# A mixture-of-experts stage: gathered rows on a longer ring, shorter candidate lists, and a third of the dots on GpSimd

## The chip, the cores and the metric

The kernel runs on one core of a Trainium2 chip. The metric is the device time of one launch in microseconds. The engines are TensorE (PE, weight loads PEld), VectorE (DVE), ScalarE (ACT), GpSimd (POOL) and SyncE (SP, which only issues DMAs); they run at the same time and meet through semaphores.

## What is computed

Two layers of a transformer-like backbone over 512 latent and 256 context tokens. Each layer mixes tokens in four ways (attention, two recurrent scans, neighbourhood attention) and then runs a product-key expert layer, "PEER". The change touches only that layer:

```python
u = LN(h) * (1 + scale2) + shift2
# 8 heads; each query half is scored against 128 keys and keeps its 16 best
# the 16 x 16 sums of the two halves' best give 16 experts a head: 128 a token
w = softmax(best sums)              # over the 16 of one head
y = sum over 128 experts e of  gelu(dot(U[e], u)) * w[e] * V[e]
h = LN(alpha * h + gate2 * y) * g + b
```

There are 16384 experts, each with a row `U[e]` and a row `V[e]` of 1024 floats.

## The kernel before

Tokens go in tiles of 128, one token a partition. A token's experts are found by **routing** (`route_step`, 33 steps a tile, all on VectorE): 16 searches of the 16 best of 128 scores (`route_search`), one pass that forms the 256 candidate sums of each head (`route_pair`), 8 searches in those (`route_best`), then the unpacking of the positions (`route_gaps`, six passes of `route_extract`, `route_finish`). Queries and scores come from TensorE (`route_query`, L2358).

The expert sum of a tile is made in 128 **rows**, row k being the k-th expert of each of the 128 tokens. `gather_row` (L2296) is an indirect DMA issued by GpSimd: 128 table rows, U and V together, 8 KB a partition, 1 MB in all, into one place of a ring. For each row VectorE makes the dots (`dot`, L3302, a multiply with a sum), ScalarE the gelu, the product with the gate and a 64-wide diagonal (`weight`, L3203, L3205, L3210), and TensorE adds the weighted V into PSUM (`weigh`, L3090), after which the place is free (`pe_used`).

The stage that changes is layer 0's, `blend_stage`. Four of its six tiles are gathered (512 rows, the loop over `step`), two are computed densely over all experts: 128 **blocks** of 128 experts each, U and V blocks loaded by SP, dots and sums by TensorE (L3156, L3167). The dense tiles need their gates as a table token by expert, so while the gathered rows run, VectorE makes two one-hot matrices a token (`pick`, L3374 and L3375), TensorE multiplies them (`form`, L3145), ScalarE copies the result into a staging area (`evict`, L3256) and SP stores it, 2 MB at a time (`store_gates`, L3000). Rows 0 to 285 (`DENSE_FROM`) are weighed on TensorE; from row 286 on TensorE works on the blocks and VectorE adds the rows itself (`add`, L3328).

The order on each engine is written out by hand: at each `step` every engine first does its part of that row and then whatever a table (`ROUTE_FROM`, `FORM_AT`, `post_at`, `blocks_at`) puts there. An engine does its list in order, so a wait holds up all behind it. The ring has seven places up to row 147 (`NARROW_AT`); from there on it has four, because the other three hold the staging area and the one-hot matrices, and later the blocks' loads. The gather of a row waits for the last user of its place:

```python
if before[n] < DENSE_FROM:
    pool.wait_ge(pe_used, before[n] + 1)
```

Layer 1's stage, `peer_stage`, gathers all four of its tiles over a ring of eight and is touched only through the routing helpers.

## Time and profile before

| | us |
|---|---|
| median of three timed runs | 5538.56 (5513.87 to 5558.14) |
| the profiled execution | 5565.62 |
| its span, first to last instruction | 5563.8 |
| blend_stage, rows 0 to 23 | 1117 to 1190 |
| blend_stage, rows 24 to 285 | 1190 to 2107.7 |
| blend_stage, dense blocks | 2107.7 to 3145 |
| blend_stage, the rest of it | 3145 to 3206 |
| peer_stage (layer 1) | 4236 to 5564 |

Times within the profile count from its first instruction. Over the whole span TensorE is busy for 4352.9 us (78%), VectorE 3699.5 (66%), ScalarE 1640.8 (29%), GpSimd 1603.1 (29%). These are averages over stages with different limits, so they are read by stretch: what an engine does in 1190 to 2107.7 us says nothing of the blocks behind it.

### The profile page before, as it was taken

To read this page: it belongs to the slowest core of one execution; us is meant where nothing else is said; L and a number is where in the kernel's file an instruction comes from. 1 tells how busy PE (TensorE), PEld (TensorE's weight loads), DVE (VectorE), ACT (ScalarE), POOL (GpSimd) and SP (SyncE) were. 2 spreads that over 40 slices of the span, in tenths; PEclk is the share of its full clock that TensorE was granted. 3 is DMA by queue.
4 is the path that set the end of the run, shared out by engine and by line. 5 is a ranking of instruction groups with operands and counts; after the bars stand their busy time and mean duration, and the time that the engine had idled before them with its cause. 6 is when DMAs were issued, how large, how long until landed. Compare 5 with 4: busy or idle time off the path is not lost. (4 is left out here: it accounts for less than half of the span.)

```text
span 5563.8 us, 86340 instructions
## 1 busy us (share of the span) xinstructions
PE 4352.9 (78%) x32668; PEld 2492.3 (45%) x32668; DVE 3699.5 (66%) x8000; ACT 1640.8 (29%) x4627; POOL 1603.1 (29%) x1647
## 2 busy tenths in 40 slices
PE   7998788867777758999899588797877767667666
PEld 3455488423344326656565345466764313122111
DVE  1675576778888955855555747655767876867644
ACT  2333322133334331111111123332223334333333
POOL 0330043043333432222222203201312444444432
PEclk9997899977787678999999789866988978777666
DMA  7776443499978888999999867602346999999998
GB/s 261 241 219 243 172 126 110 143 406 338 351 276 309 289 333 332 344 379 362 383 378 376 325 206 256 194 18 84 121 146 243 408 421 421 421 420 419 418 421 351
DMA packets 455330, 1622.84 MB, mean 292 GB/s; under 512 B 96920, under 2 KB 235848, under 8 KB 319048
## 3 DMA queue, kind: packets, MB, share of 16 engines
q0 software_dynamic: 163968, 1119.06, 51.6%
q1 hardware_dynamic: 270520, 472.51, 24.1%
q10 hardware_dynamic: 20432, 25.76, 1.4%
q8 instruction: 263, 4.31, 0.3%
q14 instruction: 147, 1.20, 0.1%
HBM read 1511.18 MB, written 109.72 MB: 291 GB/s over the span
## 5 line engine op out<-in xcount | busy, mean ns | idle before, releaser
L2669 PE MATMUL pe_ps<-pe_ring,lent 64*64 64x512 f32 x3584 | 666.5, 834 | 340.5 <-ACT lent L2730 339.5
L2296 POOL DMA_INDIRECT bl_ring<-in_peer_uv,ro_slot x399 | 488.1, 1223 | 1095.1 <-DVE lent L3328 602.7
L2783 DVE SCALAR_TENSOR_TENSOR pe_ring<-pe_ring,ro_tb 128x1024 f32<-128x1024 f32 x448 | 547.9, 1226 | 317.4 <-DMA pe_ring<-in_peer_uv,ro_slot 310.5
L2296 POOL DMA_INDIRECT pe_ring<-in_peer_uv,ro_slot x448 | 496.1, 1107 | 633.0 <-PE pe_ps L2669 609.9
L3302 DVE SCALAR_TENSOR_TENSOR bl_ring<-bl_ring,ro_tb 128x1024 f32<-128x1024 f32 x399 | 487.2, 1224 | 167.5 <-DMA bl_ring<-in_peer_uv,ro_slot 162.5
L3156 PE MATMUL bl_ps<-bl_pairT,bl_ring 128*128 128x256 f32 x2048 | 501.9, 402 | 64.4 <-DMA bl_ring<-in_dense_u 64.3
L3156 PEld LDWEIGHTS bl_ps<-bl_pairT,bl_ring 128*128 128x128 f32 x2048 | 411.6, 203 | 185.9 <-DMA bl_ring<-in_dense_u 86.5
L2669 PEld LDWEIGHTS pe_ps<-pe_ring,lent 64*64 64x64 f32 x3584 | 119.1, 164 | 832.0 <-ACT lent L2730 812.8
L3090 PE MATMUL bl_ps<-bl_ring,lent 64*64 64x512 f32 x1840 | 338.4, 820 | 195.3 <-ACT lent L3210 193.3
L3167 PE MATMUL bl_ps<-bl_ring,bl_small 128*128 128x512 f32 x1024 | 463.2, 595 | 8.2 <-DVE bl_small L3406 6.9
L2296 POOL DMA_INDIRECT first_place<-in_peer_uv,ro_slot x177 | 216.0, 1220 | 739.1 <-POOLq L128 303.6
L3203 ACT ACTIVATE bl_wts<-bl_raw 128x1 f32<-128x1 f32 x512 | 103.0, 201 | 814.9 <-DVE bl_ring L3302 635.8
L2724 ACT ACTIVATE pe_wts<-pe_raw 128x1 f32<-128x1 f32 x512 | 103.5, 202 | 748.2 <-DVE pe_ring L2783 653.7
L1049 PE MATMUL pp_ps<-pp_opening 128*128 128x439 f32 (+2 forms) x864 | 313.6, 522 | 12.9 <-issue 11.6
L1581 POOL TENSOR_TENSOR ch_m<-ch_at,ch_joins 128x256 f32<-128x256 f32 x288 | 206.1, 752 | 332.6 <-DVE ch_at L1868 332.6
L1049 PE MATMUL pp_ps<-peer_wq 128*128 128x384 f32 (+6 forms) x864 | 285.9, 491 | 12.6 <-issue 12.0
L3167 PEld LDWEIGHTS bl_ps<-bl_ring,bl_small 128*128 128x128 f32 x1024 | 193.8, 191 | 204.9 <-issue 190.7
L3406 DVE TENSOR_TENSOR bl_small<-bl_small,bl_ring 128x256 f32<-128x256 f32 x128 | 54.5, 425 | 329.4 <-ACT bl_small L3263 295.7
L1049 PEld LDWEIGHTS pp_ps<-pp_opening 128*128 128x128 f32 x864 | 166.4, 194 | 152.0 <-issue 102.0
L3090 PEld LDWEIGHTS bl_ps<-bl_ring,lent 64*64 64x64 f32 x1840 | 59.1, 162 | 375.9 <-ACT lent L3210 359.5
L3263 ACT ACTIVATE bl_small<-bl_ps 128x256 f32<-128x256 f32 x128 | 49.1, 383 | 590.6 <-PE bl_ps L3156 590.6
L1049 PEld LDWEIGHTS pp_ps<-peer_wq 128*128 128x128 f32 x864 | 161.6, 198 | 130.4 <-issue 88.2
(496 smaller groups left out, 8064.2 us busy)
## 6 DMA issues: line engine op xcount, KB each, us to landing
bl_ring<-in_dense_u SPq DMA_DIRECT2D x128, 512.0 KB, 8.6
bl_ring<-in_dense_v SPq DMA_DIRECT2D x128, 512.0 KB, 8.6
at_aw<-in_w_ada SPq DMA_DIRECT2D x10, 4096.0 KB, 13.6
peer_wq<-in_peer_wq SPq DMA_DIRECT2D x16, 1024.0 KB, 7.4
gate_dram<-bl_ring SPq DMA_DIRECT2D x8, 2048.0 KB, 11.6
bl_ring<-gate_dram SPq DMA_DIRECT2D x32, 512.0 KB, 12.8
pp_opening<-in_w_in SPq DMA_DIRECT2D x9, 1756.0 KB, 8.7
peer_wq<-in_w_in SPq DMA_DIRECT2D x9, 1756.0 KB, 11.6
```

Source lines behind the costliest of these rows:

```text
L1049: mm = pe.matmul(ps[:, RING_AT + r % 4, lo:hi], uT[:, k, i * P:(i + 1) * P], w[places[load]][:, k, lo:hi], start=(k == 0), stop=(k == KT - 1))
L1581: pool.tensor_tensor(by_pair(m[k][c % 2][:, lev]), by_pair(at[k][:]), over_pairs(joins[:, lev]), ALU.mult).then_inc(m_ready, 1)
L2296: return pool.indirect_dma_start(dst, None, table, bass.IndirectOffsetOnAxis(ap=index, axis=0))
L2669: mm = pe.matmul(ps[to, y_bank(p) + c, :], diag[rows, n % DIAGS, :], ring_row(n)[rows, D + c * 512:D + (c + 1) * 512], start=(k == 0), sto ...
L2724: act.activation(wts[p % 2][:, col], raw[p % 2][:, col], ACT.Gelu).then_inc(gelu_done, 1)
L2783: v.scalar_tensor_tensor(row, row, 1.0, tb[p % 2][:], ALU.mult, ALU.mult, accum_out=raw[p % 2][:, k:k + 1]).then_inc(dots_done, 1)
L3090: mm = pe.matmul(ps[to, y_bank(p) + c, :], diag[rows, n % DIAGS, :], ring_row(n)[rows, D + c * 512:D + (c + 1) * 512], start=(k == 0), sto ...
L3156: mm = pe.matmul(ps[:, 2 + k % 2, 0:2 * P], du[k % 2][:, kt, :], pairT[:, kt, :], start=(kt == 0), stop=(kt == KT - 1))
L3167: mm = pe.matmul(ps[:, 4 + 2 * d + c, :], act_out[k % 2][:, d * P:(d + 1) * P], dv[k % 2][:, c * 512:(c + 1) * 512], start=(k == 0), stop= ...
L3203: act.activation(wts[:, col], raw[:, col], ACT.Gelu).then_inc(gelu_done, 1)
L3302: v.scalar_tensor_tensor(row, row, 1.0, tb[p % 2][:], ALU.mult, ALU.mult, accum_out=raw[:, k:k + 1]).then_inc(dots_done, 1)
L3406: v.tensor_tensor(by_group(act_out[k % 2]), by_group(act_out[k % 2]), dg[n % 2][:, :, k % BLOCKS_A_LOAD, :], ALU.mult).then_inc(mult_done, 1)
```

## The change

Five edits, all in the expert layer.

- **Candidates.** Of the 256 sums of a head only 112 are formed: four first-half choices with all 16 second-half ones, and twelve with four. `route_best` searches 112 instead of 256 values; `route_gaps` takes five more small instructions to turn positions into pairs. This holds for both layers.
- **Staging moved.** The staging area lies in `lent` (where y, gate, g and bb of the post-norm are), the one-hot matrices in z. So the second tile's post-norm is put off from step 259 to step 300, its sum is copied out of PSUM at step 286 (`keep_sum`), and gate, g and bb are loaded again. Forms go in batches of 2 tokens, one batch each step, instead of 4 tokens every 1.5 or 2.4 steps.
- **Ring of seven** up to row 286 instead of row 146.
- **Blocks five steps later:** steps 291 to 503 instead of 286 to 498, and their first loads go out after row 285 is weighed and row 286 added.
- **Products on GpSimd:** 87 of the dots of rows 24 to 285, every third, leave VectorE. GpSimd multiplies the row (`products`, 128x1024) right behind the gather of the fifth row after it, and ScalarE adds the products up (a Copy with a sum, 128x1024) at the head of its `weight`.

```diff
+CAND_ROWS = ((0, 4, TOPK), (4, TOPK, 4))
+CAND_AT = (0, 4 * TOPK)
+CANDS = 4 * TOPK + 4 * (TOPK - 4)
...
+    for n, (first, last, wide) in enumerate(CAND_ROWS):
+        rows, at = last - first, CAND_AT[n]
+        ins = v.tensor_tensor(b["pairs"][:, hs, at:at + rows * wide].rearrange("p h (k n) -> p h k n", k=rows),
+                              halves[:, :, 0, first:last].unsqueeze(3).to_broadcast([P, nh, rows, wide]),
+                              halves[:, :, 1, 0:wide].unsqueeze(2).to_broadcast([P, nh, rows, wide]), ALU.add)
+    link(ins)
...
-    top16(v, link, b["cand"][:, h].rearrange("p a b -> p (a b)"), b["sc2"][:], b["best"][:, h, :], b["pos"][:, h, :])
+    top16(v, link, b["pairs"][:, h, 0:CANDS], b["sc2"][:, 0:CANDS], b["best"][:, h, :], b["pos"][:, h, :])
...
-ROUTE_FROM = {1: 52, 2: 104, 3: 150, 4: 198, 5: 300}
+ROUTE_FROM = {1: 52, 2: 102, 3: 152, 4: 200, 5: 300}
 RING_EARLY, RING_LATE = 7, 4
-NARROW_AT = 21 * RING_EARLY
-DENSE_FROM, DENSE_TO = 286, 498
+DENSE_FROM = 286
+NARROW_AT = 41 * RING_EARLY
+BLOCKS_FROM, BLOCKS_TO = 291, 503
 GROUP = 32
 GROUPS = 2 * P // GROUP
-BATCH = 4
+BATCH = 2
 BATCHES = 2 * P // BATCH
-FORM_AT = [152 + 3 * f // 2 for f in range(BATCHES // 2)] + [203 + 12 * f // 5 for f in range(BATCHES // 2)]
+FORM_AT = [147 + f for f in range(BATCHES // 2)] + [217 + f for f in range(BATCHES // 2)]
 BLOCKS_A_LOAD = 4
-PICKS_AT = (ROUTE_FROM[2] + 3 + ROUTE_STEPS, FORM_AT[BATCHES // 2] - 4)
+PICKS_AT = (ROUTE_FROM[2] + 3 + ROUTE_STEPS, FORM_AT[BATCHES // 2] - 3)
+KEEP_AT = DENSE_FROM
+POOL_DOTS = [n for n in range(24, DENSE_FROM) if n % 3 == 1]
+POOL_BEHIND = 5
...
-    blocks_at = {DENSE_FROM + (DENSE_TO - DENSE_FROM) * k // PK: k for k in range(PK)}
+    blocks_at = {BLOCKS_FROM + (BLOCKS_TO - BLOCKS_FROM) * k // PK: k for k in range(PK)}
...
-    post_at = {0: SLOTS + 3, 1: 2 * SLOTS + 3, 2: 3 * SLOTS + 3, 3: DENSE_TO + 4, 4: DENSE_TO + 11}
-    gate_loads = [1 + (1 if i >= CTX_TILES else 0) for i in post_tile]
+    post_at = {0: SLOTS + 3, 1: 300, 2: 3 * SLOTS + 3, 3: BLOCKS_TO + 3, 4: BLOCKS_TO + 10}
+    gate_loads = [1, 2, 3, 3, 3, 3]
...
-        staging = shared[:, 0:PK * GROUP].rearrange("p (i t) -> p i t", t=GROUP)
-        picks = shared[:, PK * GROUP:PK * GROUP + 4 * BATCH * PK].rearrange("p (w u t i) -> p w u t i", w=2, u=2, t=BATCH)
+        staging = lent.rearrange("p a n -> p (a n)")[:, D:5 * D].rearrange("p (i t) -> p i t", t=GROUP)
+        firsts, seconds = [z[:, n * 2 * BATCH * PK:(n + 1) * 2 * BATCH * PK].rearrange("p (u t i) -> p u t i", u=2, t=BATCH) for n in range(2)]
...
+                def products(n):
+
+                    row = ring_row(n)[:, 0:D]
+                    row_here(pool, n)
+                    pool.tensor_tensor(row, row, tb[n // SLOTS % 2][:], ALU.mult).then_inc(products_done, 1)
...
                     gather_row(pool, t["peer_uv"], ring_row(n), slot[p % 2][:, k:k + 1]).then_inc(row_in[place_of[n]], 16)
+                    if n - POOL_BEHIND in POOL_DOTS:
+                        products(n - POOL_BEHIND)
...
                     if step == FORM_AT[-1] + 4:
                         sp.wait_ge(gates_out, 16 * GROUPS)
-                        sp.wait_ge(formed, BATCHES)
+                        load_residual(1)
+                        load_gate(1)
+                        load_norm()
+                    if step == DENSE_FROM + 1:
+                        sp.wait_ge(pe_used, DENSE_FROM)
+                        sp.wait_ge(summed, 1)
                         load_u(0)
...
-                    if step in form_at:
-                        form(form_at[step])
+                    if step - 1 in form_at:
+                        form(form_at[step - 1])
...
-                    act.wait_ge(dots_done, n + 1)
+                    if n in POOL_DOTS:
+                        row = ring_row(n)[:, 0:D]
+                        act.wait_ge(products_done, dots_on_pool(n + 1))
+                        act.activation(row, row, ACT.Copy, accum_out=raw[:, col]).then_inc(dots_summed, 1)
+                        act.wait_ge(dots_summed, dots_on_pool(n + 1))
+                    else:
+                        act.wait_ge(dots_done, dots_on_vector(n + 1))
...
-                    if f % (GROUP // BATCH) == 0 and f:
+                    if f == 0:
+                        act.wait_ge(z_ready, 1)
+                    elif f % (GROUP // BATCH) == 0:
                         act.wait_ge(gates_out, 16 * (f // (GROUP // BATCH)))
...
-                    if step - 2 in form_at:
-                        evict(form_at[step - 2])
+                    if step - 3 in form_at:
+                        evict(form_at[step - 3])
...
+                def keep_sum():
+
+                    v.wait_ge(pe_used, 2 * SLOTS)
+                    v.wait_ge(formed, BATCHES)
+                    halves(z, 1, lambda out, x, rows, at: v.tensor_copy(out, x)).then_inc(banks_free, 1)
...
-                    dot(step)
+                    if step not in POOL_DOTS:
+                        dot(step)
+                    if step == KEEP_AT:
+                        keep_sum()
```

GpSimd's list where the third group of seven rows ends (rows 21 to 38): before, gathers alone, a place of the ring each (`first_place` is place 0, `bl_ring` the others):

```order
L2296 DMA first_place<-in_peer_uv,ro_slot 128x2048
L2296 DMA bl_ring<-in_peer_uv,ro_slot 128x2048 x6
L2296 DMA first_place<-in_peer_uv,ro_slot 128x2048
L2296 DMA bl_ring<-in_peer_uv,ro_slot 128x2048 x6
L2296 DMA first_place<-in_peer_uv,ro_slot 128x2048
```

and now, from row 28 on:

```order
L2296 DMA first_place<-in_peer_uv,ro_slot 128x2048
L2296 DMA bl_ring<-in_peer_uv,ro_slot 128x2048 x2
L2979 TENSOR_TENSOR bl_ring<-bl_ring,ro_tb 128x1024
L2296 DMA bl_ring<-in_peer_uv,ro_slot 128x2048 x3
L2979 TENSOR_TENSOR first_place<-first_place,ro_tb 128x1024
L2296 DMA bl_ring<-in_peer_uv,ro_slot 128x2048
```

Behind every third gather stands a product: the first is row 25's, behind the gather of row 30; the second is row 28's, behind the gather of row 33.

ScalarE's list in the same stretch, before (three instructions a row):

```order
L3203 ACTIVATE bl_wts<-bl_raw 128x1
L3205 ACTIVATE bl_wts<-bl_wts,ro_gates 128x1
L3210 ACTIVATE lent<-c_eye,bl_wts 128x64
L3203 ACTIVATE bl_wts<-bl_raw 128x1
L3205 ACTIVATE bl_wts<-bl_wts,ro_gates 128x1
L3210 ACTIVATE lent<-c_eye,bl_wts 128x64
```

and now, later in it, where forms run (L3313 is the copy into the staging area, 2 tokens):

```order
L3313 ACTIVATE lent<-bl_ps 128x2x128
L3254 ACTIVATE bl_ring,bl_raw<-bl_ring 128x1024
L3258 ACTIVATE bl_wts<-bl_raw 128x1
L3260 ACTIVATE bl_wts<-bl_wts,ro_gates 128x1
L3265 ACTIVATE lent<-c_eye,bl_wts 128x64
L3313 ACTIVATE lent<-bl_ps 128x2x128
```

The sum of a product (L3254) stands ahead of that row's three instructions, and a staging copy behind each row's.

## Rows read from the trace of the kernel before

**Rows 1.** Busy time of each engine by stretch, with clock, DMA share, GB/s.

```profile
1190.00:1575.00 385.00, 265.29 (x1597) 106.90 (x1594) 330.03 (x816) 136.44 (x419) 144.30 (x121) 0.70 0.92 347
1575.00:2107.70 532.70, 376.58 (x2208) 191.18 (x2207) 408.21 (x1035) 197.96 (x506) 197.33 (x138) 0.74 0.84 310
2107.70:3145.00 1037.30, 963.15 (x3368) 639.45 (x3368) 631.37 (x997) 160.15 (x571) 241.52 (x212) 0.96 0.95 364
3145.00:3206.00 61.00, 0.00 (x0) 0.00 (x0) 55.85 (x73) 11.42 (x34) 15.31 (x12) 0.54 0.66 239
4236.00:5564.00 1328.00, 911.10 (x5200) 283.43 (x5200) 913.53 (x1916) 482.62 (x1607) 569.42 (x511) 0.75 0.99 411
```

**Rows 2.** Instructions in order of time, one step: start, us, engine, line.

```profile
1472.31 1.09 PE L3090 MATMUL bl_ps<-first_place,lent 64*64 64x512 f32 x8 [1.90 <-ACT lent L3210]
...
1473.07 1.23 DVE L3302 SCALAR_TENSOR_TENSOR bl_ring<-bl_ring,ro_tb 128x1024 f32<-128x1024 f32 x1
1473.71 1.41 POOL L2296 DMA_INDIRECT first_place<-in_peer_uv,ro_slot  x1 [1.58 <-PE bl_ps L3090]
...
1474.34 0.20 ACT L3203 ACTIVATE bl_wts<-bl_raw 128x1 f32<-128x1 f32 x1 [2.08 <-DVE bl_ring L3302]
...
1474.90 0.35 ACT L3210 ACTIVATE lent<-c_eye,bl_wts 128x64 f32<-128x64 f32 x1
...
1475.30 1.99 PE L3090 MATMUL bl_ps<-bl_ring,lent 64*64 64x512 f32 x8 [1.90 <-ACT lent L3210]
...
1476.06 1.23 DVE L3302 SCALAR_TENSOR_TENSOR bl_ring<-bl_ring,ro_tb 128x1024 f32<-128x1024 f32 x1
...
1477.59 0.95 POOL L2296 DMA_INDIRECT bl_ring<-in_peer_uv,ro_slot  x1 [2.48 <-PE bl_ps L3090]
```

**Rows 3.** The same stretches, matrix products of L3090 (weigh, eight records a row).

```profile
1190.00:1575.00 385.00, 188.59 (x980) 0.70 0.92 347
1575.00:2107.70 532.70, 208.37 (x1120) 0.74 0.84 310
```

**Rows 4.** The same for L2358 (queries, sixteen records each).

```profile
1190.00:1575.00 385.00, 67.28 (x526) 0.70 0.92 347
```

**Rows 5.** The same for L3145 (forms, two records each), second stretch.

```profile
1575.00:2107.70 532.70, 104.02 (x512) 0.74 0.84 310
```

**Rows 6.** GpSimd's only product, line L1581: ns min/median/max.

```profile
L1581 POOL TENSOR_TENSOR ch_m<-ch_at,ch_joins x288: 712/726/926, 696.0 to 4095.7; 128x256 f32<-128x256 f32 x144
```

**Rows 7.** GpSimd's memsets, groups of instructions: busy us, mean ns.

```profile
L1572 POOL MEMSET ch_st<- 128x256 f32 x4 | 1.1, 311 | 498.1 <-POOLq L128 498.1
...
L3529 POOL MEMSET const-float32-0.0<- 128x1 f32 x1 | 0.1, 98 | 0.2 <-issue 0.2
```

**Rows 8.** ScalarE's 128x1024 pass with a sum, line L198.

```profile
L198 ACT ACTIVATE ro_sc<-mx_z,ro_mv x2: 1148/1148/1148, 1029.5 to 4176.8; 128x1024 f32<-128x1024 f32 x2
L198 ACT ACTIVATION_READ_ACCUMULATOR ro_sc<-mx_z,ro_mv x2: 186/186/186, 1030.6 to 4177.8; 128x1 f32 x2
```

**Rows 9.** A VectorE product with both inputs in SBUF, line L1898.

```profile
L1898 DVE TENSOR_TENSOR ch_xs<-ch_eye,ch_m x48: 417/419/1009, 697.9 to 4097.6; 128x256 f32<-128x256 f32 x48
```

**Rows 10.** Store of the gates, line L3000: who waited, landing.

```profile
  ACT bl_ring L3256: 18.0, 4
...
DMA to landing us min/median/max: 7.3/11.6/13.6
```

**Rows 11.** The page, DMA issues: KB each, us to landing.

```profile
bl_ring<-in_dense_u SPq DMA_DIRECT2D x128, 512.0 KB, 8.6
```

**Rows 12.** VectorE between 1190 and 2108 us, groups of instructions: busy, mean ns.

```profile
L3374 DVE TENSOR_SCALAR bl_ring<-bl_small 128x128 f32<-128x128 f32 x256 | 71.6, 349 | 1.6 <-DVE ro_tb L2436 0.3
...
L3375 DVE TENSOR_TENSOR bl_ring<-bl_small 128x512 f32<-128x512 f32 x64 | 43.9, 686 | 0.0
...
L2301 DVE MAX8 ro_top<-ro_sc 128x8 f32<-128x128 f32 x71 | 20.7, 291 | 18.7 <-ACT ro_sc L2410 18.7
...
L2301 DVE MAX8 ro_best<-ro_sc 128x8 f32<-128x256 f32 x36 | 15.3, 424 | 0.0
```

More of the change, by code:

```diff
@@ L2467, in route_gaps @@
     v.tensor_tensor(best[:, hs], best[:, hs], r8[:, 0, hs].unsqueeze(2).to_broadcast([P, hs.stop - hs.start, TOPK]), ALU.subtract).then_inc(gap_ready, 1)
-    for x, (op, by) in enumerate(((ALU.logical_shift_right, 4), (ALU.bitwise_and, 15))):
-        link(v.tensor_scalar(half[:, hs], pos[:, hs], by, None, op))
-        link(v.tensor_copy(posf[:, x, hs], half[:, hs]))
+    first, second, spare = posf[:, 0, hs], posf[:, 1, hs], b["i1"][:, hs]
+    for x, by in ((first, 4), (second, 2)):
+        link(v.tensor_scalar(half[:, hs], pos[:, hs], by, None, ALU.logical_shift_right))
+        link(v.tensor_copy(x, half[:, hs]))
+    link(v.scalar_tensor_tensor(first, second, -12.0, first, ALU.add, ALU.max))
+    link(v.tensor_copy(second, pos[:, hs]))
+    link(v.tensor_scalar(spare, first, -4.0, -48.0, ALU.mult, ALU.add))
+    link(v.scalar_tensor_tensor(spare, first, -16.0, spare, ALU.mult, ALU.max))
+    link(v.tensor_tensor(second, second, spare, ALU.add))
     link(v.tensor_copy(b["topf"][:, 2 * hs.start:2 * hs.stop], b["topi"][:, 2 * hs.start:2 * hs.stop]))
@@ L3053, in _ @@
                         load_gates(1)
-                    if step == 2 * SLOTS + 13:
+                    if step == post_at[1] + 8:
                         store(1)
@@ L3144, in form @@
                     for n in range(BATCH):
-                        mm = pe.matmul(ps[:, 2 + f % 2, n * PK:(n + 1) * PK], picks[:, 0, f % 2, n], picks[:, 1, f % 2, n], start=True, stop=True)
+                        mm = pe.matmul(ps[:, 2 + f % 2, n * PK:(n + 1) * PK], firsts[:, f % 2, n], seconds[:, f % 2, n], start=True, stop=True)
                     mm.then_inc(formed, 1)
@@ L3182, in _ @@
                         routing(*job)
-                    if step == DENSE_FROM - 1:
+                    if step == BLOCKS_FROM - 1:
                         dots(0)
@@ L3339, in post @@
                             link(v.tensor_tensor(scaled.rearrange("p (c n) -> p c n", c=2), ps[:, 4 + 2 * p:6 + 2 * p, :], gate.rearrange("p (c n) -> p c n", c=2), ALU.mult))
-                        elif i < 2:
-                            v.wait_ge(pe_used, SLOTS * (i + 1))
-                            v.wait_ge(tr_done, 4 if i == 0 else 6)
-                            last = halves(y, p, lambda out, x, rows, at: v.tensor_tensor(out, x, gate[rows, at], ALU.mult))
-                            if i == 1:
-                                v.sem_inc(banks_free, 1)
-                            link(last)
+                        elif i == 0:
+                            v.wait_ge(pe_used, SLOTS)
+                            v.wait_ge(tr_done, 4)
+                            link(halves(y, p, lambda out, x, rows, at: v.tensor_tensor(out, x, gate[rows, at], ALU.mult)))
+                        elif i == 1:
+                            v.wait_ge(banks_free, 2)
+                            link(v.tensor_tensor(z, z, gate, ALU.mult))
                         else:
@@ L3429, in _ @@
                 add(N - 1)
-                for i in (4, 5):
+                for i in (3, 4, 5):
                     for part in range(6):
```

65 lines of the change are left out of this document (38 added, 27 removed).

## Prediction

> **What bounds the kernel now.** I read the stretches first, then one step in order of time, then the groups of the instructions that the change adds. Behind row 285 the dense blocks keep TensorE busy for 963 of 1037 us [rows 1]: nothing in the change touches their work. `peer_stage` moves 411 GB/s at a DMA share of 0.99, 1328 us for 512 rows or 2.59 us a row [rows 1]: shorter candidate lists only shorten VectorE's list there, which is covered by the DMA. So the time is decided in rows 24 to 285. Their first part, with the ring of seven, runs 385 us for 980/8 = 122.5 rows, 3.14 us a row; the second, with the ring of four and the forms, 532.7 us for 140 rows, 3.81 us a row [rows 3]. Neither is at the DMA's rate (347 and 310 GB/s). VectorE is busy for 330 of 385 us in the first part; in the second for 408 of 532.7, and there the four places are short [rows 1]. A search step shows the pattern: from dot to dot 2.99 us, of which the dot takes 1.27 (1473.07 to the gelu that waits for it, 1474.34) and the search 1.72 [rows 2].
>
> So both cures aim at something real: more places, less on VectorE. The question is what a row waits for once they are there.
>
> **A loop through GpSimd.** A product of row n stands behind the gather of row n + 5 in GpSimd's list. That gather goes to a place of the ring of seven that row n - 2 had, so it waits until TensorE has weighed row n - 2. ScalarE takes rows in order, so row n's weights, and all behind them, wait for the product. The rows n + 1 and n + 2 come from VectorE and are ready by then; but the next product, of row n + 3, waits for row n + 1 to be weighed. Three rows thus cannot take less than one round of: gather, product, sum, weights, weigh of row n, weigh of row n + 1. Worked out:
>
> From the end of a weigh to the gather 0.30 us (1477.29 to 1477.59) [rows 2].
>
> The gather takes 144.30/121 = 1.19 us in the first part, 197.33/138 = 1.43 in the second [rows 1]. An undisturbed one takes 0.95; the one that starts inside a dot at 1473.71 takes 1.41 and ends 0.82 behind the dot's end [rows 2].
>
> GpSimd's product: only a 128x256 one is in the trace: 726 ns [rows 6]. With 98 ns fixed, GpSimd's shortest instruction, 1024 columns take 4 x 0.628 + 0.098 = 2.61 us; with 311 ns fixed (a whole 256-wide memset) 1.97; with nothing fixed 2.90 [rows 6, 7]. I take 2.61, the row of the same operation with the smallest fixed part that GpSimd shows. It may wait for VectorE as the gather does, whose mean is 0.24 and 0.48 over the undisturbed one; I take these.
>
> To ScalarE 0.04, as from a dot to its gelu [rows 2]; the sum over 1024 columns 1.148 + 0.186 = 1.33 us [rows 8]; 0.04 for its own wait; gelu to diagonal 1474.34 to 1475.25, 0.91; to TensorE 0.05 [rows 2].
>
> The weighs of row n and of row n + 1 take 188.59/122.5 = 1.54 us each in the first part, 208.37/140 = 1.49 in the second [rows 3]. Single ones take 1.09 and 1.99 us [rows 2], 1.8 times apart, as the two levels of TensorE's clock are (2.4 and 1.2 GHz); the granted clock was 0.70 and 0.74 in the mean [rows 1], and as TensorE's work per us hardly changes, I keep the means.
>
> That is 6.71 + 2 x 1.54 = 9.79 us for three rows in the first part and 7.19 + 2 x 1.49 = 10.17 in the second. Of TensorE's other work only what stands between weigh n and weigh n + 1 lengthens the round, a third of it; the rest fits into the 6.7 us in which TensorE waits. The queries are 67.28 us [rows 4], so a third is 22 in the first part and, as there are two tiles in each, 22 again in the second; the forms 104.02 [rows 5], so 35.
>
> First part: 122.5/3 = 40.8 rounds, 399 + 22 = 421 us, against 385. Second: 46.7 rounds, 475 + 22 + 35 = 532 us, against 532.7. The ring of seven does remove its old wait (four places for a row that has to land, be dotted and weighed), and the new round costs the same.
>
> The Trainium skill, GPSIMD Engine Reference, section 3.1, gives 4497 ns for a GpSimd `tensor_tensor` of 2048 floats; half of that, an estimate of 2.25 us, would make the 87 rounds 32 us shorter, and the forecast 5586. No run here shows that size.
>
> **The other parts.**
>
> VectorE's dots: 87 x 1.27 = 110 us leave VectorE. They no longer set the pace where the round is longer than VectorE's list: a search row then has 2/3 x 1.27 + 1.72 = 2.57 us against 3.3 to 3.4. Where routing and forms meet (rows 155 to 187 and 203 to 235) a row's picks are added, 2 x (71.6 + 43.9)/256 = 0.90 [rows 12]: 3.5, and while a product runs a dot is held up. Both limits lie together there; I add 0.2 us for each of the 66 rows, 13 us (0 to 30).
>
> Candidates: an instruction over 256 values takes 424 ns, over 128 291 [rows 12], so 112 save 0.15 each and 0.75 a head, 6 us a tile, less some 1.2 for the five small ones in `route_gaps`. In rows 24 to 285 and in the blocks it is covered (by the round, by TensorE); ahead of `peer_stage`'s first gathers little of it lies on the path: -2 us. If VectorE set the pace everywhere, it would be worth 25.
>
> Stores of the gates: a store lands after 11.6 us, and the copy that starts the next group waits for it on ScalarE. Before, copies came every 1.5 or 2.4 rows, 6 to 9 us apart, and this cost 18.0 us in four waits [rows 10]. Now a copy follows every row, 3.8 us apart: 7.8 us at six of the seven borders (six rows without forms lie at the other), 47 in all, with all weights queued behind. Rows that have landed and products already made win a part back; I take 28 (0 to 47).
>
> Post-norm and copy: the second tile's post-norm goes from the gathered rows into the blocks, where VectorE is busy for 61% [rows 1]: nothing. The copy at step 286 waits for the last form, whose picks VectorE made six steps ahead; the dots behind it, and the adds for which the blocks' loads wait, are not late by it.
>
> Blocks' start: the first loads now wait for the last store (11.6 us) and for row 286, and then land after 8.6 [rows 10, 11]; the first block, which came at once at 2107.7, comes some 18 us after the last weigh. In return five rows fewer are left behind the last block, in the 61 us in which VectorE is busy for 56 [rows 1], at 2.6 us (a dot and an add): -13. Sum +5.
>
> **Sum.** 421 + 532 + 13 + 28 = 994 us for what took 917.7, so +76; with +5 and -2 it is +79. Against the profiled execution's 5565.6 that gives 5645; the median of the timed runs lies 27 us below that execution, so I forecast 5538.6 + 79 = **5618 us**. Changes within 1% (5483 to 5594) are about what these runs, 44 us apart, can't tell from none.
>
> **Bounds.** Product 1.97 to 2.90: -56 to +25 us. Its wait for VectorE none to a whole dot of 1.2: -32 to +73. Weighs all at 2.4 or all at 1.2 GHz: -74 to +83; stores -28 to +19. Some of these will offset each other: 5555 to 5690 for this case by itself.
>
> **The rivals.**
>
> Even: the change gives back what it takes. The product at its lower end and hardly any wait for VectorE take 88 us off: 5530. TensorE's clock alone could do nearly the same. For it: the only product in the trace is of 256 columns. Against: it needs two terms at their ends at once. Chance 0.30 that it ends within 1%.
>
> Faster: the round is not the limit, the ring of seven and the lighter VectorE are. Then the first part comes near the DMA's 2.59 us a row, say 2.65: 325 us; the second is VectorE's at about 3.3 (3.5 where routing and forms meet, less elsewhere), 462, and 28 for the stores: 815, so -103, and with +3 about 5440. It decides where three rows take less than 3 x 2.59 = 7.8 us: with weighs of 1.5, product and wait would have to be under 0.9 us together, which is less than a third of what rows 6 and 7 give. For it: a link of the round may overlap with another where I add them up. Chance 0.22.
>
> Shut out: VectorE and GpSimd keep each other waiting: a VectorE product with both inputs in SBUF takes 417 ns and up to 1009 in the stage where GpSimd multiplies beside it [rows 9], so 0.59 of the other's 0.73. Scaled to 2.61 a dot could lose up to 2.1 us, and the product a whole dot. The product's wait at its upper end is +73, and in the 66 rows where VectorE is full 22 dots lose half of the 2.1 each, +23. That is +96 on the forecast, 5714; it decides against the forecast from a mean wait of about 0.7 us on. Chance 0.10. The Trainium skill, SBUF — State Buffer, section "Who interferes with whom", has this as a rule: a VectorE instruction with two SBUF inputs and a GpSimd instruction that reads SBUF exclude each other, and the later one fully blocks. By that rule the dots taken off VectorE are in part paid back there; the trace agrees for the 256-wide products, 417 against 1009 ns.
>
> **Chances.** The forecast, slower by over 1%, 0.38; even 0.30; faster 0.22; shut out 0.10. Slower by over 1% is the first and the last, 0.48. The range from 5440 to 5700 leaves out the lower half of "faster" (0.11) and the upper end of "shut out" (0.07).
>
> **What would show it.** In the changed kernel's profile: GpSimd's product at 2.6 us; GpSimd idle ahead of gathers until a weigh, ScalarE idle until GpSimd's product, about 9.8 and 10.2 us from product to product; VectorE busy for clearly less than 330 of the first part, and that part no shorter than 385; GB/s below 347 there; waits of some 8 us for the gates' store; the first block some 18 us behind the last weigh. I am wrong if the products take under 1 us, if ScalarE waits for VectorE rather than GpSimd, or if rows come every 2.6 us; wrong in size if weighs run at another clock than before.

## The result, and the profile after

The changed kernel takes 5590.41 us in the median of four runs (5580.83 to 5620.20), the kernel before beside it 5527.47 us. The ratio is 1.0122 with a 95% interval of 1.0088 to 1.0156: 67 us slower (49 to 86); the medians alone lie 63 us apart. The forecast was 79 us slower, 5618 us with a range of 5440 to 5700. That the change costs more than 1% is likely but not certain: the interval reaches a little below.

The profiled execution took 5598.83 us (span 5596.8). Busy time by stretch, first the rows 24 to 146, then the rows 147 to 285, the wait for the first block, the blocks, the mixing of layer 1, and `peer_stage` (columns as in [rows 1]):

```profile
1191.00:1620.50 429.50, 265.81 (x1595) 114.93 (x1595) 309.02 (x757) 178.79 (x498) 251.65 (x164) 0.74 0.87 314
1620.50:2157.80 537.30, 359.01 (x2214) 184.54 (x2207) 425.48 (x1006) 250.11 (x664) 281.94 (x184) 0.82 0.85 302
2157.80:2176.20 18.40, 0.02 (x3) 0.00 (x0) 16.52 (x23) 4.75 (x11) 4.10 (x3) 0.59 0.97 356
2176.20:3208.00 1031.80, 952.10 (x3353) 637.14 (x3354) 620.81 (x995) 157.85 (x564) 242.83 (x210) 0.95 0.95 366
3238.00:4269.40 1031.40, 821.55 (x9296) 584.42 (x9296) 653.09 (x1496) 303.20 (x675) 200.88 (x310) 0.86 0.45 144
4269.40:5597.00 1327.60, 914.72 (x5200) 274.70 (x5200) 892.90 (x1946) 483.61 (x1608) 561.37 (x512) 0.75 0.99 411
```

The same stretches of the kernel before, where [rows 1] have other ends:

```profile
1190.00:1576.00 386.00, 266.29 (x1607) 107.33 (x1603) 330.09 (x817) 136.44 (x419) 144.30 (x121) 0.70 0.92 347
1576.00:2107.70 531.70, 375.58 (x2202) 190.74 (x2196) 408.15 (x1035) 197.96 (x506) 197.33 (x138) 0.74 0.84 310
3182.00:4234.60 1052.60, 851.33 (x9296) 604.38 (x9296) 649.32 (x1483) 300.34 (x672) 199.61 (x309) 0.83 0.44 141
```

| us | before | after | |
|---|---|---|---|
| rows 24 to 146 | 386.0 | 429.5 | +43.5 |
| rows 147 to 285 | 531.7 | 537.3 | +5.6 |
| last weigh to first block | 0 | 18.4 | +18.4 |
| from the last block's dots to the last gather | 44.6 | 30.4 | -14.2 |
| mixing of layer 1 | 1052.6 | 1031.4 | -21.2 |

The last line is no effect of the change. Those are the same 9296 matrix products, and the stretch took 1003 to 1053 us over the 14 profiles of this study, at granted clocks of 0.83 to 0.88. Parts of `blend_stage` are therefore compared by stretch below, and whole kernels by their medians. "Rows 24 to 146" is always the time from the end of the weigh of row 23 to that of row 146.

**What ends the waits.** In rows 24 to 146, where ScalarE waited 195 us for VectorE's dots before, it now waits for GpSimd. Before (us in total, times, longest):

```profile
ACT bl_wts L3203 <- DVE bl_ring L3302: 174.3, 87, 10.7
...
ACT bl_wts L3203 <- DVE first_place L3302: 20.8, 11, 3.3
```

and after:

```profile
POOL bl_ring L2296 <- PE bl_ps L3139: 143.8, 71, 6.6
ACT bl_ring L3254 <- POOL bl_ring L2979: 134.2, 35, 9.2
...
ACT bl_wts L3258 <- DVE bl_ring L3359: 40.9, 23, 6.7
...
ACT first_place L3254 <- POOL first_place L2979: 24.4, 6, 5.8
```

One round there, in order of time (start, us), from the product of row 28 to that of row 31:

```profile
1202.55 2.35 POOL L2979 TENSOR_TENSOR first_place<-first_place,ro_tb 128x1024 f32<-128x1024 f32 x1
...
1204.93 1.06 ACT L3254 ACTIVATE first_place<-first_place 128x1024 f32<-128x1024 f32 x1 [5.36 <-POOL first_place L2979]
...
1207.08 1.98 PE L3139 MATMUL bl_ps<-first_place,lent 64*64 64x512 f32 x8 [4.41 <-ACT lent L3265]
...
1208.83 3.64 PE L3139 MATMUL bl_ps<-bl_ring,lent 64*64 64x512 f32 x16
...
1209.36 0.95 POOL L2296 DMA_INDIRECT first_place<-in_peer_uv,ro_slot  x1 [2.52 <-PE bl_ps L3139]
...
1211.07 1.73 POOL L2296 DMA_INDIRECT bl_ring<-in_peer_uv,ro_slot  x1 [0.75 <-PE bl_ps L3139]
...
1212.81 2.36 POOL L2979 TENSOR_TENSOR bl_ring<-bl_ring,ro_tb 128x1024 f32<-128x1024 f32 x1
...
1213.73 2.52 DVE L3359 SCALAR_TENSOR_TENSOR bl_ring<-bl_ring,ro_tb 128x1024 f32<-128x1024 f32 x1
1215.20 1.06 ACT L3254 ACTIVATE bl_ring<-bl_ring 128x1024 f32<-128x1024 f32 x1 [6.58 <-POOL bl_ring L2979]
```

The round takes 10.26 us: product, sum, weights, the weighs of rows 28 and 29 (the sixteen records at 1208.83 are rows 29 and 30), and only then the gather of row 36 and, behind it, the next product. Over the 40 rounds of the first part the median is 9.91 us, the mean 10.49. The row of 1213.73 shows something else: a dot that starts inside a product takes 2.52 us instead of 1.22 and ends 1.1 us behind the product.

In rows 147 to 285 the waits are mixed; the last row is the store of the gates:

```profile
ACT bl_wts L3258 <- DVE bl_ring L3359: 118.6, 55, 5.7
DVE lent L3441 <- PE bl_ps L3194: 85.7, 40, 11.4
ACT bl_ring L3254 <- POOL bl_ring L2979: 71.1, 36, 4.9
ACT lent L3313 <- DMA gate_dram<-lent: 38.8, 6, 8.2
```

There the picks, which were hardly spoken of in the prediction, are held as the dot was. GpSimd's product, then VectorE, in one step near 1730 us:

```profile
1730.31 2.36 POOL L2979 TENSOR_TENSOR first_place<-first_place,ro_tb 128x1024 f32<-128x1024 f32 x1
...
1730.45 0.28 DVE L2304 MAX8 ro_best<-ro_sc 128x8 f32<-128x112 f32 x1
...
1730.85 0.27 DVE L2305 FIND_INDEX8 ro_pos<-ro_best,ro_sc 128x8 uint32<-128x112 f32 x1
1731.15 1.87 DVE L3441 TENSOR_SCALAR lent<-bl_small 128x128 f32<-128x128 f32 x2
```

The search runs beside the product at full speed; the two picks, 0.60 us together elsewhere, last until the product has ended. The lines of product, pick and dot by themselves (ns min/median/max):

```profile
L2979 POOL TENSOR_TENSOR bl_ring<-bl_ring,ro_tb x74: 2347/2362/3692, 1193.0 to 2147.9; 128x1024 f32<-128x1024 f32 x74
...
L3441 DVE TENSOR_SCALAR lent<-bl_small x256: 332/344/3164, 1610.2 to 2140.0; 128x128 f32<-128x128 f32 x128
...
L3359 DVE SCALAR_TENSOR_TENSOR bl_ring<-bl_ring,ro_tb x340: 1209/1220/3780, 1125.8 to 3241.3; 128x1024 f32<-128x1024 f32 x170
```

38 of 256 picks are held, 74 us in all over their usual 0.345, and 15 of the 24 dots that meet a product, 24 us, all of these in rows 24 to 146. Before, none was. The two kinds are not all that is held. Instructions of routing and of the post-norm meet a product now and then, such as the one that unpacks positions (128x128, 0.23 us elsewhere):

```profile
L2480 DVE TENSOR_SCALAR ro_half<-ro_pos x28: 173/219/2982, 1079.9 to 5176.6; 128x128 uint32<-128x128 uint32 x16, 128x32 uint32<-128x32 uint32 x8, 128x64 uint32<-128x64 uint32 x4
```

Such other instructions lose 14 us in rows 24 to 146 and 11 us in rows 147 to 285. A product can be held as well: the longest takes 3692 ns.

### The profile page after: what moved, and what is told of

It reads as the page before. It is cut to its first block and busy times, and to the rows that moved or that the text cites. A ratio compares the mean times of both kernels' runs of the same rounds, so it can differ in the third digit from the quotient of the medians.

```text
span 5596.8 us, 86734 instructions
## 1 busy us (share of the span) xinstructions
PE 4307.9 (77%) x32668; PEld 2466.8 (44%) x32668; DVE 3673.6 (66%) x7975; ACT 1737.5 (31%) x4865; POOL 1787.5 (32%) x1734
## 5 line engine op out<-in xcount | busy, mean ns | idle before, releaser
L3359 DVE SCALAR_TENSOR_TENSOR bl_ring<-bl_ring,ro_tb 128x1024 f32<-128x1024 f32 x340 | 437.3, 1288 | 105.2 <-DMA bl_ring<-in_peer_uv,ro_slot 101.8
L2296 POOL DMA_INDIRECT first_place<-in_peer_uv,ro_slot x162 | 184.5, 1139 | 691.2 <-POOLq L128 306.5
L1581 POOL TENSOR_TENSOR ch_m<-ch_at,ch_joins 128x256 f32<-128x256 f32 x288 | 207.7, 759 | 326.1 <-DVE ch_at L1868 326.1
L1049 PE MATMUL pp_ps<-peer_wq 128*128 128x384 f32 (+6 forms) x864 | 283.1, 487 | 12.3 <-issue 12.0
```

Source lines behind the costliest of these rows:

```text
L1049: mm = pe.matmul(ps[:, RING_AT + r % 4, lo:hi], uT[:, k, i * P:(i + 1) * P], w[places[load]][:, k, lo:hi], start=(k == 0), stop=(k == KT - 1))
L1581: pool.tensor_tensor(by_pair(m[k][c % 2][:, lev]), by_pair(at[k][:]), over_pairs(joins[:, lev]), ALU.mult).then_inc(m_ready, 1)
L2296: return pool.indirect_dma_start(dst, None, table, bass.IndirectOffsetOnAxis(ap=index, axis=0))
L3359: v.scalar_tensor_tensor(row, row, 1.0, tb[p % 2][:], ALU.mult, ALU.mult, accum_out=raw[:, k:k + 1]).then_inc(dots_done, 1)
```

## The experiments

Two theories were set against each other: the **round** (three rows cannot be faster than one loop through GpSimd, ScalarE and TensorE), and the **exclusion** (a product of GpSimd and an instruction of VectorE keep each other out). No kernel here leaves out or changes part of the output's computation. The ratio is to the kernel before, timed beside the run. The three columns on the right come from one profile a kernel. In the five kernels without products in rows 147 to 285 (e1, e4, e5, e6, e8; e10 and e11 have their forms elsewhere) that part took 493 to 495 us; e2 and e4, which do the same in rows 24 to 146, differ by 10 us there. All times are us; "24-146" and "147-285" are the two parts, "block" is the wait from the last weigh to the first block.

| | median | ratio to before | 24-146 | 147-285 | block |
|---|---|---|---|---|---|
| before | | | 386 | 531 | 0 |
| changed | 5590 | 1.0122 [1.0088, 1.0156] | 429 | 537 | 18 |
| e1 no products | 5482 | 0.9931 [0.9901, 0.9962] | 366 | 494 | 26 |
| e2 behind four | 5577 | 1.0104 [1.0039, 1.0168] | 398 | 549 | 26 |
| e3 behind three | 5566 | 1.0082 [1.0051, 1.0114] | 389 | 552 | 26 |
| e4 first part only | 5512 | 0.9946 [0.9910, 0.9982] | 388 | 493 | 27 |
| e5 idle products | 5505 | 0.9969 [0.9941, 0.9997] | 402 | 495 | 26 |
| e6 idle memsets | 5494 | 0.9928 [0.9897, 0.9959] | 370 | 494 | 27 |
| e7 candidates alone | 5490 | 0.9941 [0.9909, 0.9974] | 375 | 521 | 0 |
| e8 behind dot, first part | 5477 | 0.9915 [0.9880, 0.9950] | 368 | 493 | 26 |
| e9 behind dot, all | 5504 | 0.9931 [0.9895, 0.9967] | 367 | 515 | 28 |
| e10 rest at borders | 5468 | 0.9882 [0.9844, 0.9919] | 367 | 483 | 27 |
| e11 loads first | 5475 | 0.9889 [0.9849, 0.9929] | 368 | 484 | 11 |
| e12 behind six | 5775 | 1.0438 [1.0369, 1.0507] | 520 | 658 | 12 |

**e1, no products.**

```diff
-POOL_DOTS = [n for n in range(24, DENSE_FROM) if n % 3 == 1]
+POOL_DOTS = []
...
```

> The changed kernel with an empty list of products: VectorE makes all dots again, ScalarE adds nothing up; ring of seven, 112 sums, staging and blocks stay as changed. Round theory (three rows cannot be faster than one round of gather, product, sum, weights and two weighs through GpSimd, ScalarE and TensorE): the loop is gone, VectorE's list sets the pace. Rows 24 to 146, which took 427 us with products, come back to the 382 us of the kernel before or a little under, 370 to 382; rows 147 to 285 go from 539 to 490 to 520, as a row with search, picks and dot has some 3.9 us of VectorE's work; 5590 less 70 to 105 is 5485 to 5520. Rival, the loss lies in what came along (one form a step, the stores of the gates, seven places): no more than 20 us come back, 5570 to 5590. Rival, the products do relieve VectorE and without them it is worse: above 5600.

Both parts come back and more, 63 and 43 us: the products alone make the change a loss. What is left of the change is faster than the kernel before. The rival that the loss lies in what came along is out, and so is the rival that it is worse without them.

**e2 and e3, the distance of the product.**

```diff
-POOL_BEHIND = 5
+POOL_BEHIND = 4        (e3: 3)
```

> One number changed: a product stands behind the gather of the fourth row after its own, not the fifth. That gather waits for the weigh of row n - 3, which is the last row with a product, so a round loses one weigh and what TensorE does between two weighs. Round theory: 0.30 + 1.14 + 2.36 + 0.03 + 1.28 + 0.91 + 0.05 + 1.72 = 7.8 us for three rows instead of 10.5 in the mean, and VectorE or the DMA become the limit at 2.7 to 2.9 us a row: rows 24 to 146 in 330 to 360 us instead of 427. In rows 147 to 285 VectorE's list with searches, picks and products in its way is the limit, 500 to 535 instead of 539. Total 5460 to 5510. Exclusion theory (what costs is that VectorE's dots and GpSimd's products keep each other waiting): as many products of the same length, so both parts within 15 us of the changed kernel, 5575 to 5605.

> The same number at three. The gather ahead of the product then waits for the weigh of row n - 4, so the round spans six rows and is no limit any more; but a product may stand on GpSimd until its row has landed (6 to 7 us behind its gather) and hold up the next gather. Round theory: rows 24 to 146 no longer than with four, 330 to 360 us, or up to 380 if the wait for landing shows as GpSimd idle ahead of products; total 5460 to 5520. Exclusion theory: within 15 us of the changed kernel, 5575 to 5605.

Half a hit. The first part gets 31 and 40 us shorter, and ScalarE's wait for GpSimd there falls from 159 us (134.2 + 24.4) to 22 in e3, so the round did cost. The two waits that are left in e3:

```profile
ACT bl_ring L3254 <- POOL bl_ring L2979: 13.9, 6, 2.8
...
ACT first_place L3254 <- POOL first_place L2979: 8.1, 3, 3.0
```

But 398 and 389 are far from 330 to 360, and with 10 us between e2 and e4 the two can't be told apart: with the loop out of the way something else holds the rows. The second part is not shorter at all. There a product of e2 lies ready for 3.1 us (median) before ScalarE takes it, and ScalarE waits 244 us for VectorE's dots, where it waited 140 in the changed kernel (118.6 above, and 21.0 for the first place):

```profile
ACT bl_wts L3258 <- DVE bl_ring L3359: 211.7, 68, 5.8
...
ACT bl_wts L3258 <- DVE first_place L3359: 32.7, 11, 4.4
```

The round theory alone doesn't carry. In e2, 27 dots of the first part are held inside products, 49 us; in e3 20, 33 us. In the second part picks and dots together lose 91 us in e2 and 76 in e3, beside 74 in the changed kernel.

**e4, products in the first part only**, behind the fourth gather.

```diff
+POOL_DOTS = [n for n in range(24, 147) if n % 3 == 1]
```

> Products behind the fourth gather, but only for the rows 25 to 145; from row 147 on VectorE makes all dots. It tells the two parts apart. Round theory alone: the second part's round at four would be short, so products there help VectorE, and taking them out costs: rows 147 to 285 some 10 to 30 us longer than with four throughout. Exclusion theory for the second part (a pick or dot of VectorE that starts inside a product stands until its end, 38 picks and 24 dots in the changed kernel, about 100 us lost): taking them out costs nothing or gains up to 30 us, rows 147 to 285 in 490 to 515 us. First part as with four throughout.

The second part takes 493 us without products and 549 with them (e2): the second prediction is the exclusion's, and it holds. By itself this shows that products cost 56 us there with the loop short, not through what; e9 tells that. The first part took 388 us, not e2's 398.

**e5 and e6, idle work on GpSimd.** VectorE makes all dots as in e1; GpSimd works beside it for nobody. In both runs the load of a residual waits until step 120, because the idle work writes where it lands.

```diff
+IDLE_WORK = [n for n in range(24, 110) if n % 3 == 1]
...
+    pool.tensor_tensor(z, ring_row(n)[:, D:2 * D], tb[n // SLOTS % 2][:], ALU.mult).then_inc(products_done, 1)
```

and in e6 in its place

```diff
+    pool.memset(z, 0.0).then_inc(products_done, 1)
+    pool.wait_ge(products_done, 2 * IDLE_WORK.index(n) + 1)
+    pool.memset(z, 0.0).then_inc(products_done, 1)
```

> As e1 (VectorE makes all dots), but GpSimd multiplies as well: behind the gather of the fifth row after rows 25, 28, to 109 (29 rows) a 128x1024 product of the row's V half with the tile's tokens, into memory that is not used then. Nobody waits for it but the load of a residual that is needed later; the output does not change. e1 took 366 us for rows 24 to 146. Exclusion theory (a dot of VectorE and a GpSimd product keep each other out of SBUF, and the later one stands until the other ends): a dot every 3 us meets nearly every product and loses 1 to 2 us, so 29 to 58 us more: 395 to 424 us. Round theory alone (a product costs only because weights wait for it): no more than the gathers being 2.4 us later, which seven places cover: 366 to 375.

> As e5, with two GpSimd memsets over 128x1024 each in place of each idle product: GpSimd is held for about as long, writes as much, but reads nothing from SBUF. Exclusion theory in the form that it is the reading that is shared: dots are not held up, rows 24 to 146 in 366 to 378 us. If what costs in e5 is only that GpSimd is busy and gathers go out later, e6 shows the same 395 to 424 as e5.

This is the cleanest pair. 29 products that nothing waits for cost 36 us (366 to 402); 58 memsets, 1.92 us a pair beside the product's 2.36, cost 4. The memsets:

```profile
L2987 POOL MEMSET lent<- x29: 965/966/977, 1191.4 to 1437.6; 128x1024 f32 x29
...
L2989 POOL MEMSET lent<- x29: 951/951/1382, 1192.4 to 1438.6; 128x1024 f32 x29
```

VectorE's dots in e5:

```profile
L3370 DVE SCALAR_TENSOR_TENSOR bl_ring<-bl_ring,ro_tb x414: 1209/1220/4092, 1132.1 to 3177.4; 128x1024 f32<-128x1024 f32 x138
```

and in e6:

```profile
L3370 DVE SCALAR_TENSOR_TENSOR bl_ring<-bl_ring,ro_tb x414: 1210/1220/1299, 1124.0 to 3137.8; 128x1024 f32<-128x1024 f32 x138
```

The longest dot is 4092 ns in the one and 1299 in the other. In e5 23 dots are held by 40 us in sum, and five other instructions by 11, beside the 36 us that the part is longer. That GpSimd is busy, or that gathers go out later, costs next to nothing: e6 with 370 us is where the exclusion theory put it (366 to 378). The Trainium skill, SBUF — State Buffer, section "Who interferes with whom", has it so: an instruction of VectorE with two SBUF inputs contends with a GpSimd instruction that reads SBUF, not with one that only writes; and `tensor_scalar`, although it has one input, can enter a mode that takes the shared ports. The runs agree for the dot (held, 4092 ns) and the memset (no dot over 1299 ns). The picks, which are such `tensor_scalar`s, are held too (3164 ns); in which mode they ran no view shows.

**e7, the candidates alone**, put into the kernel before (the constants CAND_ROWS to CANDS, `route_pair`, `route_best` and `route_gaps` of the change).

> The kernel before with the 112 candidate sums alone. e1 is 42 us below the kernel before; this tells how much of it the candidates are. VectorE saves some 6 us a tile, two tiles of routing in each part: rows 24 to 146 in 370 to 380 us instead of 386, rows 147 to 285 in 515 to 528 instead of 531; total 5500 to 5518 beside 5525. Rival, the candidates are worth hardly anything and the ring of seven is all of it: 5520 to 5530.

34 us less, where 7 to 25 were expected: 11 and 10 in the two parts. The rest lies in stretches where the same work differs from run to run, so it is not placed. e1 beside e7 shows what the ring of seven, the moved staging and the later blocks do together: 9 and 27 us less in the two parts, and 26 us given back ahead of the first block; the medians, 5482 and 5490, do not tell them apart.

**e8 and e9, the product behind a dot.** As e3, and one wait more, in e8 for the first part's products alone, in e9 for all.

```diff
                     row_here(pool, n)
+                    pool.wait_ge(dots_done, dots_on_vector(n))
                     pool.tensor_tensor(row, row, tb[n // SLOTS % 2][:], ALU.mult).then_inc(products_done, 1)
```

> Products for rows 25 to 145 only, behind the third gather after the row, as in e3, and each waits in addition until VectorE has made the dot of the row before. VectorE's next two jobs are searches, 3.4 us without a dot, and the product of 2.4 us falls into them. It differs from e3 in the first part by this wait alone; there rows 24 to 146 took 389 us, and e1 without products 366. Exclusion theory: hardly a dot is held, VectorE's list for three rows is 2 x 1.27 + 3 x 1.72 = 7.7 us: rows 24 to 146 in 320 to 350 us, the second part as in e1, total 5440 to 5468. If products cost for another reason (ScalarE's sums, the gathers behind them, the clock): the wait can only make it later, 385 to 410 us, total 5500 to 5530.

> As e8 (a product stands behind the third gather after its row and waits for VectorE's dot of the row before), for all 87 rows. It differs from e3 by that wait alone, now in rows 147 to 285 too, where e3 took 552 us and the kernel without products 494. There a product that starts behind a dot falls into a search (1.6 us) and meets the pick behind it only with its end. Exclusion theory: picks are held for 0.8 us instead of 2, some 1.5 us a product less: 500 to 525 us, total 5490 to 5525 beside 5566 of e3. If products cost there for another reason (ScalarE's sum of 1.2 us and staging copy in one row, or the round through GpSimd): 545 to 560 us, total 5540 to 5560.

A wait that is added makes both parts faster: 389 to 368 and 552 to 515. In e9 one dot is held, and the picks lose 39 us instead of 71. In the second part the held time falls by 36 us and the part gets 37 us shorter. The picks in e3, and then in e9 (ns min/median/max):

```profile
L3441 DVE TENSOR_SCALAR lent<-bl_small x256: 331/343/2982, 1572.4 to 2119.5; 128x128 f32<-128x128 f32 x128
```

```profile
L3442 DVE TENSOR_SCALAR lent<-bl_small x256: 333/346/2412, 1562.3 to 2065.7; 128x128 f32<-128x128 f32 x128
```

The other half of e8's expectation failed: 368 us, not 320 to 350. The two parts of e9, and under them those of e1:

```profile
1195.70:1563.10 367.40, 254.20 (x1587) 106.10 (x1587) 285.19 (x750) 181.10 (x498) 247.86 (x164) 0.76 0.91 358
1563.10:2077.90 514.80, 355.62 (x2215) 185.30 (x2211) 389.81 (x1008) 249.95 (x663) 269.01 (x186) 0.82 0.82 312
```

```profile
1193.70:1560.00 366.30, 264.95 (x1591) 104.21 (x1587) 317.26 (x840) 135.30 (x416) 134.44 (x123) 0.71 0.95 363
1560.00:2054.20 494.20, 342.19 (x2215) 180.01 (x2211) 392.42 (x1094) 198.97 (x571) 171.53 (x139) 0.84 0.87 324
```

VectorE is busy for 32 us less in e9's first part (285 beside 317), and the part is no shorter. Stretch by stretch e8 gains 6 us in rows 52 to 84, where searches run, and loses 9 in rows 85 to 104, where VectorE has little to do; in rows 24 to 51 both run at the DMA's rate (405 and 421 GB/s, DMA share 1.00 and 1.01). The rows 52 to 84 and 85 to 104 of e8, and under them those of e1:

```profile
1270.00:1367.00 97.00, 72.61 (x488) 34.80 (x488) 80.07 (x254) 46.06 (x131) 64.42 (x43) 0.81 0.92 357
1367.00:1430.00 63.00, 44.07 (x293) 20.54 (x289) 33.88 (x46) 29.53 (x83) 49.36 (x30) 0.78 0.90 354
```

```profile
1270.00:1373.00 103.00, 78.67 (x488) 34.41 (x488) 89.57 (x273) 33.86 (x107) 32.92 (x33) 0.73 0.95 354
1373.00:1427.00 54.00, 44.01 (x289) 20.57 (x290) 35.82 (x61) 21.80 (x70) 21.42 (x20) 0.78 0.96 373
```

So VectorE's dots were not what bounds this part throughout, and even products that hold hardly a dot win nothing there. What holds e8 in rows 85 to 104 was not settled. The trace points at GpSimd's own list: GpSimd is busy for 49 of 63 us there (21 of 54 in e1) and waits 1.5 us for a place of the ring (31 us in e1), and VectorE's dots wait 22 us for rows to land (11 us in e1). No run tests it.

**e10, a rest at the borders of the store.** As e1.

```diff
+FORM_AT = [at + f + f // (GROUP // BATCH) for at in (144, 217) for f in range(BATCHES // 2)]
```

> No products, as e1, and one step without a form behind each group of 16: forms at steps 144 to 210 and 217 to 283 instead of 147 to 210 and 217 to 280, so that a store of the gates has one row's time more before ScalarE wants the staging area back. In e1 ScalarE waits for stores six times, 51 us in all, and the row at such a border takes 8 to 13 us instead of 3.2. Theory, the stores' waits lie on the path one for one: each gets shorter by a row, 2.4 to 3.5 us, six borders, 15 to 20 us: rows 147 to 285 in 474 to 482 us, total 5458 to 5470. Rival, rows in reserve make up for them: 490 to 497 us, total 5478 to 5490.

The waits of ScalarE for the store, in e1 and then in e10:

```profile
ACT lent L3312 <- DMA gate_dram<-lent: 51.0, 6, 10.4
```

```profile
ACT lent L3312 <- DMA gate_dram<-lent: 39.4, 6, 8.6
```

11.6 us less of waiting, and the part 11 us shorter (494 to 483): this is what a store's wait that lies on the path one for one would give. Three of the forms now stand ahead of the part, where rows 24 to 146 took 1 us longer, so up to some 3 us of the 11 may be theirs (an estimate: a form's picks take 1.1 us of VectorE, two of 0.344 and one of 0.42). The row's time that each store was given took off less than expected (474 to 482). This is the fastest median of the study, 5468 us, 1.2% below the kernel before.

**e11, the blocks' loads ahead of the last store's wait.** As e10, with SyncE's order changed; three loads for the second tile's post-norm also move behind the blocks' first loads.

```diff
                     if step == DENSE_FROM + 1:
                         sp.wait_ge(pe_used, DENSE_FROM)
                         sp.wait_ge(summed, 1)
                         load_u(0)
+                        load_u(1)
+                        load_v(0)
+                        sp.wait_ge(gates_out, 16 * GROUPS)
                         load_gates(0)
...
```

> As e10, and SyncE issues the loads of the first two U blocks and the first V block before it waits for the last store of the gates, not after. In e1 the first block came 26 us behind the last weigh, and it was U's load that TensorE waited for, issued only when the store had landed. Theory, the store's landing is on that path: the first block 13 to 18 us behind the last weigh instead of 26, the gates' load then the last to come and given back in part at the first block; total 6 to 12 us below e10. Rival, gathers and gates' loads take the DMA's rate away and the blocks behind wait instead: within 4 us of e10.

The first block does come 11 us behind the last weigh instead of 27, but the blocks take 1043 us instead of 1019. TensorE now waits twice for U, 15.9 us the longer time:

```profile
PEld bl_ps L3203 <- DMA bl_ring<-in_dense_u: 27.9, 2, 15.9
```

The waiting stayed at 27 to 28 us, split in two; nothing is gained. The likely reason, not tested, is that the next U load stands behind the same wait in SyncE's list.

**e12, behind six.**

```diff
-POOL_BEHIND = 5
+POOL_BEHIND = 6
```

> The changed kernel with one number the other way: a product behind the gather of the sixth row after its own. That gather waits for the weigh of row n - 1, so the round takes in the weigh of a third row. Round theory: 10.5 us a round in rows 24 to 146 become 12.1 to 13.0, 41 rounds: 495 to 535 us instead of 429; rows 147 to 285 longer by 1.5 us a round, 46 rounds, 590 to 620 instead of 537; total 5700 to 5780. Exclusion theory alone: as many products of the same length, 415 to 445 and 525 to 550 us, total 5575 to 5605.

The first part takes 520 us, and a round 12.05 us in the median: with the third weigh in the loop it is 2.14 us longer, 41 rounds 88 us, of the 91 by which the part grew. Nothing else differs from the changed kernel; exclusion alone had foreseen at most 16 us. The second part grew by 120 us, more than the 53 to 83 expected; ScalarE takes a product there 0.06 us after its end in the mean, 45 of 46 at once, so the product comes last there too, and the round is on the path in that part as well.

## Why the prediction was right, and where not

**The round through GpSimd: right, in the first part.** Forecast 9.79 us and a share of the queries, 10.3 with it and 421 us in all; measured 9.91 in the median, 10.49 in the mean, 429 us in all. Its links in the mean: the gather ahead of a product 1.15 (1.19 taken), the product 2.42 (2.61, and 0.24 of waiting), from the sum to the gelu 1.27 (1.37), 0.91 to the diagonal as taken, the weigh of the product's row 1.72 and that of the next 1.66 (1.54 each). So shorter products and longer weighs offset each other. The product by itself takes 2.36 us in the median; the Trainium skill's GPSIMD Engine Reference, section 3.1, had led to an estimate of 2.25, which is nearer than 2.61. e12, e2 and e3 show the loop by its dose: 520, 429, 398, 389 us at a distance of six, five, four, three, the last two alike within what such parts vary.

**The exclusion: a rival at 0.10, and it was at work together with the round.** It was set against the forecast, as if one of the two had to decide. With the round out of the way it is what remains of the products' loss: 21 of 23 us in the first part (e3 to e8 beside e3 to e1), 37 of 58 in the second (e3 to e9 beside e3 to e1). "While a product runs a dot is held up" was written for dots alone, with 13 us for 66 rows. The step that failed is this term: it left out the picks, since the row that showed the exclusion [rows 9] has two SBUF inputs and a pick has one. The picks lost 74 us. The other held instructions, 25 us in both parts, were not in it either.

**The second part: the round again, but not alone.** Forecast 532 for the round there, with 13 and 28 beside it, 573 in all; measured 537. The round was on the path: ScalarE took 42 of the 46 products 0.03 us after their end. By the prediction's own sign, whether ScalarE waits for GpSimd or for VectorE, the part is mixed: 85 us for products (71.1 above, and 13.4 for the first place) and 140 for VectorE's dots. But a shorter round did not shorten the part (e2 549, e3 552): VectorE's list, with the held picks in it, is as long as the round at a distance of five. "Both limits lie together there", the prediction says of 66 rows; it gave VectorE's side 13 us in all, and for the rest of the part "They no longer set the pace", which holds in the first part only. Against e1 the part is 43 us longer, and VectorE is busy for 33 us more (425 beside 392): 74 us of held picks and 11 of other held instructions, against 46 dots of 1.27, 58 us, that it no longer makes, are 27 of these; the rest is not taken apart. For three rows the forecast was 11.4 us of round with TensorE's share, and 12.3 with the 13 and 28 on top; measured is 11.69 in the mean (11.24 in the median), so the 41 us beside the round did not come on top of it in full. e2's 12 us above the changed kernel go with 16 us more of held picks and dots; e3 has 2 us more held, and why it is 15 us longer stays open.

**The stores: sized too low, 28 taken.** ScalarE waits 38.8 us at six of the seven borders, where the prediction had 47 before rows in reserve win a part back; the row at such a border takes 8 to 11 us, where one takes 3.4 in the median, and in e10 the part gets shorter by about as much as the waits do. They seem to win little back.

**The blocks' start and end: right.** 18.4 us (18 forecast) and -14.2 (-13).

**The candidates: small in the sum, too low by themselves.** -2 us was the part ahead of `peer_stage`; the two heads' searches there take 3.5 us instead of 5.0, and no run shows what this part was worth alone. That the candidates are covered in rows 24 to 285 cannot be said of a kernel without products: alone they are worth 34 us (14 to 50 by the interval), near the 25 that the prediction gave for a kernel in which VectorE sets the pace.

In the two profiles `blend_stage` grew by 53 us where 81 were forecast: 8 too little in the first part, 36 too much in the second. That the medians lie 63 us apart and not 53 is less than what the mixing of layer 1 varies by itself.

## What to carry to other kernels

A dot moved to a second engine pays only if the loop that the move closes is shorter than the pace without it: write down which earlier row's work the moved instruction stands behind, and count every engine once around; one place in a list was worth 91 us here, the other way 31. Then look at what runs beside it: time taken off VectorE can come back as held instructions, unless the GpSimd work is placed beside instructions that it does not hold. The best part of a change of five edits can be the smallest: take out the main one and time the rest.

## What the runs showed of the hardware

- A GpSimd product that reads two SBUF operands (2.36 us) holds a VectorE `tensor_scalar` of one SBUF operand, 128x128, from 344 ns up to 3164, one of integers from 0.23 us up to 2982 ns, and a dot from 1220 up to 4092. Over 112 values MAX8, FIND_INDEX8 and MATCH_REPLACE8 beside it keep their 278, 269 and 259 ns.
- The product is held too: up to 3692 ns in the changed kernel.
- GpSimd memsets of 1.92 us in its place hold no dot (1299 ns at most).
- A wait put ahead of the product, so that it starts behind a dot, made two stretches 21 and 37 us faster.
